# Mean squares of x in two token pieces, and half of x's second half loaded one step earlier

## What was changed

The first half of x is loaded in two pieces of 256 tokens, the second after the rows of k = 0. Each piece's squares are summed by TensorE alone, block by block into one column per tile, without VectorE's folds; the root and reciprocal are taken of 128x2, a diagonal matrix is built and spread over the partitions, and ScalarE copies the result. Half of x's second half is issued ahead of the rows of k = 7 in place of after them. One fold of its squares stands at k = 6, where half a rotary table was made; that table half is made after the loop's folds. The second half's sums stand ahead of tile 4, not tile 5, of k = 7.

```diff
@@ SyncE
-            def x_load(half, q):
-                sp.dma_start(xt[:, half, 2 * q:2 * q + 2, :], x_t[half, q]).then_inc(x_in[4 * half + q], 16)
+            def first_load(piece):
+                for j in range(2):
+                    n = 2 * piece + j
+                    sp.dma_start(xt[:, 0, 4 * j:4 * j + 4, piece_of(piece)[1]],
+                                 x_t[n].rearrange("p (k t) -> p k t", k=4)).then_inc(x_in[n], 16)
+
+            def second_load(q):
+                sp.dma_start(xt[:, 1, 2 * q:2 * q + 2, :],
+                             x_t[4 + q].rearrange("p (k t) -> p k t", k=2)).then_inc(x_in[4 + q], 16)
...
-            for q in range(4):
-                x_load(0, q)
+            first_load(0)
             for k in range(NK):
+                if k == 1:
+                    first_load(1)
+                if k == NK - 1:
+                    second_load(0)
+                    second_load(1)
...
-            for q in range(4):
-                x_load(1, q)
+            for q in (2, 3):
+                second_load(q)
@@ TensorE
-            def add_rows(b, first=False, last=False):
-
-                return pe.matmul(bank[7], ones[:, :], x_sq[:, b, :], start=first, stop=last)
+            def sum_piece(piece):
+
+                for b in (6, 7):
+                    take(b, x_std, piece + 1)
+                for j in range(2):
+                    pe.wait_ge(x_squared, 2 * piece + j + 1)
+                    for t in range(2):
+                        block = slice((2 * piece + t) * P, (2 * piece + t + 1) * P)
+                        for k in range(4 * j, 4 * j + 4):
+                            sums = pe.matmul(bank[6 + t][:, SUM:SUM + 1], x_sq[:, k, block], ones[:, 0:1],
+                                             start=(k == 0), stop=(k == NK - 1))
+                sums.then_inc(x_ssq, 1)
+
+            def spread_piece(piece):
+
+                tokens = piece_of(piece)[1]
+                take(7, x_set, piece + 1)
+                pe.wait_ge(x_diag, piece + 1)
+                pe.matmul(bank[7][:, tokens], ones[:, :], x_sq[:, 2, tokens], start=True, stop=True
+                          ).then_inc(x_spread, 1)
...
-            keep_busy(8)
-            take(7, x_std, 1)
-            pe.wait_ge(x_summed, 1)
-            add_rows(0, first=True)
             keep_busy(2)
-            pe.wait_ge(x_folded, 3)
-            add_rows(4)
-            pe.wait_ge(x_folded, 4)
-            add_rows(6, last=True).then_inc(x_ssq, 1)
-
+            sum_piece(0)
             keep_busy(6)
...
-            keep_busy(10)
-            for piece, projections in enumerate((early, late)):
+            spread_piece(0)
+            keep_busy(16)
...
+            first_products(0, PROJ[0:2])
+            sum_piece(1)
+            first_products(0, PROJ[4:5])
+            spread_piece(1)
+            first_products(0, PROJ[5:6])
+            first_products(1, PROJ[2:4])
+            first_products(1, PROJ[6:N_FIRST])
             for k in range(1, NK):
                 pe.wait_ge(h_lo[0], k + 2)
                 for n, (kind, s, b) in enumerate(PROJ[:N_FIRST]):
-                    if k == NK - 1 and n == 5:
-
-                        take(7, x_std, 2)
-                        pe.wait_ge(x_summed, 4)
+                    if k == NK - 1 and n == 4:
+
+                        take(7, x_std, 3)
+                        pe.wait_ge(x_summed, 3)
@@ ScalarE
-            for q in range(4):
-                squares(0, q)
-            root(0)
+            first_squares(0)
+            root(1, slice(0, 2), ps[3][:, :, SUM])
             act.wait_ge(silu_mm, 1)
             act.activation(silu_rows[:, :], ps[0][:, :, :].rearrange("p a c -> p (a c)"), ACT.Copy).then_inc(silu_set, 1)
+            set_piece(0)
             split_w(0)
             high_h(0, 0, 0)
-            high_h(0, 0, 1)
+            first_squares(1)
+            root(2, slice(2, 4), ps[3][:, :, SUM])
...
             scale_column(1)
+            set_piece(1)
+            high_h(0, 0, 1)
@@ VectorE
-            def inverse_root(half, piece=None):
-                tokens = piece_of(piece)[1]
-                dve.wait_ge(x_std, half + 1)
-                dve.reciprocal(r_x[:, half, tokens], r_x[:, half, tokens]).then_inc(x_rstd, 1)
+            def inverse_root(n, blocks):
+
+                width = blocks.stop - blocks.start
+                dve.wait_ge(x_std, n)
+                dve.reciprocal(rstd_c[:, blocks], std_c[:, blocks]).then_inc(x_rstd, 1)
+                dve.wait_ge(x_rstd, n)
+                dve.tensor_tensor(root_diag[:, blocks, :], const("identity").unsqueeze(1).broadcast_to([P, width, P]),
+                                  rstd_c[:, blocks].unsqueeze(2).broadcast_to([P, width, P]), ALU.mult
+                                  ).then_inc(x_diag, 1)
...
-            inverse_root(0, 1)
+            sum_scale(1)
+            inverse_root(2, slice(2, 4))
+            sum_shift(1)
             scaled(0, 0, 1)
-            sum_scale(1)
+            scaled(0, 1)
             low_h(0, 0, 1)
-            sum_shift(1)
             for k in range(1, NK):
-                scaled(0, k)
+                if k > 1:
+                    scaled(0, k)
...
                 elif k == 6:
-                    make_table(1, tab_kb[:, :, :, :], slice(0, NT), NT, 1)
-            for q in (1, 2, 3):
+                    add_squares(1)
+            for q in (2, 3):
                 add_squares(q)
+            make_table(1, tab_kb[:, :, :, :], slice(0, NT), NT, 1)
```

More of the change, by code:

```diff
@@ L71 @@
 N_FIRST = 7
+SUM = 8
 DONE = {(kind, s): n + 1 for n, (kind, s, _) in enumerate(PROJ)}
@@ L213, in hymba_kernel @@
         wo_in = [sem(f"wo_in{i}") for i in range(2)]
-        angle_done, x_folded, gate_mult = sem("angle_done"), sem("x_folded"), sem("gate_mult")
+        angle_done, gate_mult = sem("angle_done"), sem("gate_mult")
         column_step = sem("column_step")
@@ L454, in _, with first_products @@
             last.then_inc(mod_first, 1)
-            early = [p for p in PROJ[:N_FIRST] if p[1] < HT // 2]
-            late = [p for p in PROJ[:N_FIRST] if p[1] >= HT // 2]
-            keep_busy(10)
-            for piece, projections in enumerate((early, late)):
+            spread_piece(0)
+            keep_busy(16)
+            def first_products(piece, tiles):
                 pe.wait_ge(h_lo[0], piece + 1)
-                for kind, s, b in projections:
+                for kind, s, b in tiles:
                     take_for(kind, s, b)
@@ L521, in turn @@
                 last.then_inc(turned, 1)
-            take(7, x_set, 1)
-            pe.wait_ge(x_diag, 1)
+            take(7, x_set, 3)
+            pe.wait_ge(x_diag, 3)
             pe.matmul(bank[7], ones[:, :], x_sq[:, 2, :], start=True, stop=True).then_inc(x_spread, 1)
@@ L729, in _, with first_squares, second_squares, root @@
             act.activation(silu_c, param("c"), ACT.Silu).then_inc(setup_act, 1)
[L731 to L736, removed]
-                               ).then_inc(x_squared, 1)
[L739 to L743, removed]
+            def first_squares(piece):
+                tokens = piece_of(piece)[1]
+                for j in range(2):
+                    act.wait_ge(x_in[2 * piece + j], 16)
+                    act.activation(x_sq[:, 4 * j:4 * j + 4, tokens], xt[:, 0, 4 * j:4 * j + 4, tokens], ACT.Square
+                                   ).then_inc(x_squared, 1)
+            def second_squares(q):
+                act.wait_ge(x_in[4 + q], 16)
+                act.wait_ge(x_spread, 2)
+                act.activation(x_sq[:, 2 * q:2 * q + 2, :], xt[:, 1, 2 * q:2 * q + 2, :], ACT.Square
+                               ).then_inc(x_squared, 1)
+            def root(n, columns, sums):
+                act.wait_ge(x_ssq, n)
+                if n == 1:
+                    act.wait_ge(setup_dve, 1)
+                elif n == 3:
+                    act.wait_ge(x_diag, 2)
+                act.activation(std_c[:, columns], sums, ACT.Sqrt, bias=eps, scale=1.0 / D
+                               ).then_inc(x_std, 1)
+            def set_piece(piece):
+                tokens = piece_of(piece)[1]
+                act.wait_ge(x_spread, piece + 1)
+                act.activation(r_x[:, 0, tokens], bank[7][:, tokens], ACT.Copy).then_inc(x_set, 1)
             def split_w(k):
@@ L755, in high_h @@
                     act.wait_ge(u_done[1], k + 1)
-                    act.wait_ge(x_ssq, 2)
+                    act.wait_ge(x_ssq, 3)
                 act.wait_ge(shift_done, k + 1)
@@ L806, in _ @@
                 for q in second_half.get(k, ()):
-                    squares(1, q)
+                    second_squares(q)
                 if k == 4:
@@ L812, in _ @@
             act.activation(wkva_hi[:, :, :], wkva_raw[:, :, :], ACT.Copy).then_inc(kva_hi_done, 1)
-            root(1)
+            root(3, slice(0, HT), bank[7][:, 0:HT])
             def square_heads(job, kind, s):
@@ L842, in _ @@
```

(18 more changed lines are left out.)

## The program it belongs to

```python
mod = jax.nn.silu(c) @ w_ada + b_ada
shift, scale, gate = jnp.split(mod, 3, axis=-1)
h = _rmsnorm(x, norm_gain) * (1.0 + scale[:, None, :]) + shift[:, None, :]
proj = h @ w_in                      # k and v of all 1024 tokens are needed on every core
...                                  # rms norm and rotation of q and k
ya = _windowed_gqa_sink(qa, ka, va, sink_a)     # window of 128 tokens to either side
yb = _diff_attention(qb, kb, vb, lam, subln_gain, lambda_init)
y = jnp.concatenate([ya * jax.nn.silu(ga), yb * jax.nn.silu(gb)], axis=-1) @ w_out
return x + gate[:, None, :] * y
```

## The kernel as it stood

| | |
|---|---|
| median of 3 runs | 229.46 us (228.15 to 233.22) |
| the profiled execution, time | 228.12 us |
| its span on the slowest core (core 6) | 226.2 us |
| spans of cores 0 to 7 | 222.3, 223.8, 222.6, 224.5, 222.8, 224.2, 226.2, 224.7 us |
| mean granted TensorE clock of the same cores | 1.0, 1.0, 1.0, 0.985, 1.0, 1.0, 0.975, 0.985 |
| busy share of the span: PE, DVE, ACT, POOL | 92%, 69%, 43%, 34% |
| 31 to 50 us: PE, DVE busy of 19 us; DMA share | 18.73, 18.23 us; 1.00 |
| 70 to 80 us: granted clock | 0.59 |

### One profiled run, no edit

The page is one execution under the profiler, slowest core; times in us unless marked ns, Lnnn a source line. Parts: engine busy times, 40 slices in busy tenths (PEclk is TensorE's granted clock), DMA queues, the critical chain, the costliest instruction groups (busy, mean ns, idle before and its releaser), DMA issues.

```text
span 226.2 us, 2751 instructions; the slowest of 8 cores (222.3 to 226.2 us)
## 1 busy us (share of the span) xinstructions
PE 208.3 (92%) x979; PEld 154.9 (68%) x979; DVE 155.1 (69%) x265; ACT 96.3 (43%) x179; POOL 77.7 (34%) x82
## 2 busy tenths in 40 slices
PE   0988859999889999999999999999998999999994
PEld 0948647776675799888888658645676667578763
DVE  2769999999898999996653213306777776568313
ACT  2365245845864553333321211207436536965100
POOL 0000000000000520999659857952208896400000
PEclk9999999999995599999999999999999999999998
DMA  2999999999900003000037319499991328800002
GB/s 56 292 325 334 325 332 340 324 327 306 314 20 0 0 3 93 0 0 3 0 119 254 94 56 272 190 244 293 339 363 57 93 71 189 347 0 0 0 3 93
DMA packets 8511, 36.59 MB, mean 162 GB/s; under 512 B 1201, under 2 KB 1841, under 8 KB 6706
## 3 DMA queue, kind: packets, MB, share of 16 engines
q1 hardware_dynamic: 8498, 36.42, 50.4%
HBM read 35.89 MB, written 0.52 MB: 161 GB/s over the span
## 4 chain that ended last, share of the span: by engine, by line
PE 63%; DVE 19%; ACT 7%; DMA 4%; issue 4%; SPq 1%; DVEq 0%; ACTq 0%
PE ps L414 8%; PE ps L416 8%; PE ps L415 8%; PE ps L586 7%; PE ps L662 6%; DMA xt<-in_x_t 4%; PE ps L495 3%; PE ps L576 3%; PE ps L615 3%; DVE wk L1100 2%; PE ps L520 2%; DVE wv L1100 2%; DVE h_a L1091 2%; PE ps L545 2%; DVE ada_raw L1065 2%
## 5 line engine op out<-in xcount | busy, mean ns | idle before, releaser
L1435 POOL TENSOR_TENSOR rot<-kn,tab_kb 128x256 f32<-128x256 f32 x8 | 7.0, 900 | 77.8 <-DVE kn L1172 77.8
L1450 POOL TENSOR_TENSOR gate_in<-gate_in,small 128x512 f32<-128x512 f32 x16 | 17.1, 1068 | 16.5 <-DMA gate_in<-in_w_gate 16.5
L1453 POOL TENSOR_TENSOR gate_row<-gate_row,gate_in 128x512 f32<-128x512 f32 x16 | 21.3, 1328 | 1.3
L414 PE MATMUL ps<-wk,h_a 128*128 128x512 f32 x32 | 13.3, 417 | 4.8 <-DVE wk L1100 2.9
L1158 DVE TENSOR_REDUCE stat<-sq 128x8 f32<-128x512 f32 (+1 forms) x7 | 4.7, 668 | 16.9 <-ACT sq L824 10.0
L1080 DVE SCALAR_TENSOR_TENSOR xt<-xt,small,r_x 128x512 f32<-128x512 f32 (+1 forms) x17 | 13.7, 813 | 1.6 <-ACT r_x L844 1.5
L414 PE MATMUL ps<-wv,h_a 128*128 128x512 f32 x32 | 14.1, 440 | 0.7 <-ACT r_x L844 0.7
L415 PE MATMUL ps<-wv,h_a 128*128 128x512 f32 x32 | 13.7, 427 | 0.0
L416 PE MATMUL ps<-wv,h_a 128*128 128x512 f32 x32 | 13.6, 426 | 0.0
L414 PE MATMUL ps<-wv,h_b 128*128 128x512 f32 x32 | 13.2, 413 | 0.0
L414 PE MATMUL ps<-wk,h_b 128*128 128x512 f32 x32 | 13.0, 408 | 0.0
(11 more groups left out here) (231 smaller groups left out, 573.6 us busy)
## 6 DMA issues: line engine op xcount, KB each, us to landing
xt<-in_x_t SPq DMA_DIRECT2D x8, 512.0 KB, 8.8
w_slot<-in_w_kv SPq DMA_DIRECT2D x8, 512.0 KB, 10.4
gate_in<-in_w_gate SPq DMA_DIRECT2D x16, 256.0 KB, 3.3
ada_raw<-in_ada SPq DMA_DIRECT2D x3, 1024.0 KB, 14.9
ada_more<-in_ada SPq DMA_DIRECT2D x2, 1024.0 KB, 14.7
ada_third<-in_ada SPq DMA_DIRECT2D x2, 1024.0 KB, 16.6
w_qb<-in_w_own SPq DMA_DIRECT2D x1, 2048.0 KB, 9.7
w_qa<-in_w_own SPq DMA_DIRECT2D x1, 2048.0 KB, 10.1
```

Of the source, the lines that this page charges most:

```text
L414: pe.matmul(o, h_of(slot, 0, k), w[:, k, 0, 0:n], start=(k == 0), stop=False)
L1450: pool.tensor_tensor(gate_in[:, n % 2, :], gate_in[:, n % 2, :], silu_c[:, n // 2:n // 2 + 1].broadcast_to([P, CW]), ALU.mult).then_inc(ga ...
L1453: pool.tensor_tensor(gate_row[:, half], gate_row[:, half], gate_in[:, n % 2, :], ALU.add).then_inc(gate_sum, 1)
```

## Expected

VectorE was taken to set the pace from about 17 to 66 us, with DMA as full, and TensorE to bind afterwards; about zero at the start plus 0.7 to 1 us saved at the end gave 228.2 us, range 225.2 to 230.8.

## Timing with the edit

Change in run time: +3.9%.

The changed kernel takes 237.88 us (median of 4 runs, 237.45 to 243.65) against 229.01 us for the kernel before: a ratio of 1.039, 95% interval 1.0306 to 1.0474. It is slower by 3.9%, where 228.2 us had been forecast.

What follows compares the result with a forecast made beforehand.

Steps and rivals of the forecast that it cites:

- the start of the loop at "about zero": Start of the loop: first product some 3 us earlier, lead lost to DMA waits, gain about zero.
- The slower side that was named: Early stage: DMA waits between 128x1 products drop the clock, or k = 7's megabyte lands later; about 231.5 us.
- The end of the loop: Loop's end: k = 7 block 0.6 us late, VectorE's last fold about 1 us sooner, TensorE's 0.72 us wait gone.
- Two terms: Loop's end: k = 7 block lands near 54.9 us; fold at k = 6 costs about 1.24 us, table about 1.4.
- the up to 3 us hoped for from that: Wait ahead of the second half's sums: if core 6's clock stays up there, up to 3 us more go.
- The block of k = 3: Early loop: this row block lands at 33.3 us again, as bytes ahead are the same, then the old pace repeats.
- A wait of the kind that had been forecast: Early loop, at the block of k = 3: VectorE's early lead of some 3 us turns into waits for DMA.

Runs made afterwards that it cites:

- this first part of the change alone: Kernel before plus x's first half in two pieces, squares summed by TensorE, roots spread; loop's end as before: 238.16 us, ratio 1.0404.
- this part alone: Kernel before with half of x's second half loaded ahead of k = 7, one fold at k = 6, table behind folds, sums ahead of tile 4: 230.01 us.

## Afterwards

### Why the prediction was wrong

The prediction, 228.2 us, was made for a kernel that gains 0.7 to 1 us at the end of the loop and nothing at its start. The kernel took 237.9 us. Figures for single steps are from core 6.

**The failed step: the start of the loop at "about zero".** It was argued that the two reciprocals and the folds leave VectorE, that the first product starts 3 us earlier, and that the lead is then lost waiting for the row block of k = 3 of `w_ada`, which lands at 33.3 us. Only what leaves VectorE was counted. What TensorE gets in exchange was taken as free: 64 passes of 128x1 for the sums (a float32 matmul of this kind is two passes), a spread of the roots over the partitions for each piece, and a longer last row of fillers (matmuls whose results nobody uses, 32 passes for 20), in one in-order queue that VectorE waits for twice. The first product started 4.5 us later (27.05 against 22.59 us), and VectorE read the block of k = 3 at 41.55 us, 8.2 us late, when it had lain in memory since 31.8. With this first part of the change alone the kernel took 238.2 us, a ratio of 1.040.

**The main cause: narrow sum matmuls, during which TensorE's clock stands at or falls to its low level.** In the changed kernel the granted clock is 0.54 from 16 to 27 us (0.5 is 1.2 GHz, 1.0 is 2.4 GHz) after 32 passes that stream one column each; in the kernel before it is 1.00 there. With 128 columns per pass in place of one, the clock stays at 1.00 in that stretch, 92 passes are done in it in place of 55, and the loss falls from 3.9% to 0.9%. The 12 filler passes behind the sums then take 1.50 us on all eight cores, in place of 2.7 to 2.9. One column of ones in the fillers of the kernel before, and nothing else changed, brought the low clock on all eight cores too and made VectorE's read of the block of k = 3 2.7 us late (medians over the cores); what that costs the kernel is not shown. In the changed kernel the low clock costs 0.8 us in the first piece's sums (4.46 us against 3.63 for the same passes at full clock), 1.4 in the 12 filler passes (2.91 against 1.50), 1.6 in the matmuls of the first weight column (3.41 against 1.84), 0.5 in the spread (1.20 against 0.68) and 2.4 in the 32 filler passes (6.10 against 3.73): 6.7 us of TensorE's queue, all of it ahead of the first product.

The Trainium skill, page "TensorE: Matmul & The Clock Gate", section "Part 1: The HAM clock gate", says that the low clock is the default and that activity releases it. The traces agree in this: the first passes of every kernel here take 0.21 to 0.23 us each, later ones of the same shape about 0.12, and in the changed kernel the clock came back during the long filler of 128 columns. Without that filler the kernel took 241.0 us in place of 237.9. But that an engine is busy was not enough here: TensorE is busy in all of 12 to 24 us of the changed kernel, and the clock falls and stays low.

**The second cause: the order in TensorE's queue.** The second piece's sums stand behind the first products and the filler, and VectorE has no other work until their root comes. With 128 columns it still waited 2.8 us for it, and the kernel was 0.9% slower than before. With these sums moved ahead of the first products and half the fillers the wait was 1.1 us and the ratio 0.999. In all three kernels VectorE reads the block of k = 3 some 9 us (8.6 to 9.3) after its reciprocal for the second piece. This reciprocal came at 32.47 us in the changed kernel, at 27.85 with 128 columns, and at 24.62 with the sums moved as well.

**The slower side that was named.** "Waits for DMA, with longer rows of 128x1 products between them, drop the clock in the early stage", at 231.5 us. The clock did drop around the 128x1 products. But no wait for DMA was needed, TensorE was busy throughout from 12 to 27 us, and the price was 8.9 us, not 2, since both pieces' roots and the first products wait in that one queue. The chance given to slower by over 2%, 0.08, was far too low.

**The end of the loop.** Forecast: the block of k = 7 lands 0.6 us after the time at which it was read, and VectorE's last fold ends about 1 us sooner. With this part alone the block was read 2.0 us later (56.29 against 54.33 us, after a wait of 1.4), the last fold ended at 67.55 us against 66.45, 1.1 later, and the ratio was 1.0001 (0.9965 to 1.0037). Two terms were mis-sized. The load took 12.8 us against 9.5, just the 3.3 us that had been estimated for the extra megabyte, but it was also issued 1.4 us later, most of it (0.95 us) for issuing the two loads of x ahead of it. And half of the rotary table was put at about 1.4 us, where its row shows 0.76 for both of its operations together: the fold that took its place at k = 6 (1.22 us) costs VectorE 0.5 us more there, not less. From the read of the block to the last fold VectorE saved 0.9 us in place of about 1.4. TensorE's wait of 0.72 us ahead of the second half's sums did go, and the clock from 65 to 75 us read 1.00 in place of 0.65; the up to 3 us hoped for from that did not show in the kernel's time. How much of the 1.1 us lost ahead of it the better clock made up was not separated.

**The block of k = 3.** That its landing would bind, at 33.3 us, did not show in the changed kernel (VectorE came 10 us after it). With 128 columns and the sums moved, VectorE read it at 33.9 us, against 33.34 in the kernel before: even then taking 3.5 us of reciprocals off VectorE brought nothing forward. A wait of the kind that had been forecast came two blocks earlier: VectorE waited 2.0 us for the load of the block of k = 1, and then 1.1 us more for the second root.

What is left open: why these passes hold the clock low was not tried beyond the number of columns (the 16 passes of one column of the first weight column, which follow wide fillers in the kernel before, left the clock at 1.00); and how much of the last 0.9% was the order of the sums and how much the shorter filler was not separated, since both were changed in one run. Part of the loop runs at a granted clock near 0.81 in several kernels here (50 to 75 us in the changed one); no run isolates it, and from the read of k = 3 to that of k = 7 the delay grew by 0.9 us only, 0.7 of that a wait for DMA.

### What to carry to other kernels

Work moved to TensorE is not free: list what stands behind it in its queue, and who waits for that. A row of matmuls with one column is as long as the same row with 128 (3.6 to 3.7 us for 32 passes at full clock), but here it came with the low clock, and what followed it took nearly twice as long (2.91 us in place of 1.50); try such sums with wide operands, and read the time of one pass before and after them. Take a filler away only after looking at the clock behind it: here the kernel without it took some 2 to 3 us more.

### What the runs showed of the hardware that was not expected

- A float32 pass with one column of output takes 0.113 us at full clock (3.63 us for 32) and one with 128 columns 0.117 (3.73 us for 32); at the low clock one with one column takes 0.213 (6.83 us for 32). Between 1 and 128 columns the time of a pass hardly differs; the clock afterwards does (0.54 and 1.00 from 16 to 27 us).
- The granted clock in the profile can read 1.00 while the passes go at the low clock's pace. On core 2 of the changed kernel it reads 1.00 from 10 to 28 us:

```profile
10.00:28.00 18.00, 18.00 (x84) 17.82 (x84) 6.08 (x14) 6.74 (x10) 0.00 (x0) 1.00 0.97 307
...
10.34 6.83 PE L439 MATMUL ps<-ones,x_sq 128*128 128x1 f32 x32
```

  The 32 passes take 6.83 us, 0.213 each, which is the low clock's pace; this core read the block of k = 3 at 44.92 us, the latest of the eight. The Trainium skill, page "TensorE: Matmul & The Clock Gate", section "Part 1: The HAM clock gate", warns that clock events in a trace have been seen to be unreliable; here the duration of a pass was the surer reading.
- The clock differs from core to core in one execution: the first product of the changed kernel starts at 22.95 us on core 3 and at 29.90 us on core 2.
